# The down-projection's products between the half-size steps, as two matmuls of 256 columns per pass instead of one of 512

### What is the reference?

```python
def swiglu(x, wgu, wd):
    gate, up = jnp.split(x @ wgu, 2, axis=-1)
    return (jax.nn.silu(gate) * up) @ wd

for i in range(DEPTH):
    h = h + 0.5 * swiglu(rms_norm(h, ffn1_norm[i]), ffn1_wgu[i], ffn1_wd[i])
    ...   # attention, chunked gating, cross attention
    h = h + 0.5 * swiglu(rms_norm(h, ffn2_norm[i]), ffn2_wgu[i], ffn2_wd[i])
return rms_norm(h, final_norm)
```

### What does the change do?

`gap` calls a new function that issues each of the three passes twice, once for the first 256 columns and once for the last 256, with the same weights. The order of the passes, the sums, the semaphores and the PSUM banks stay as they are; each half has a weight load of its own. The first and the last chunk go on with 512 columns.

```diff
                     return product(ps[:, bank, :], weights[0], weights[1], hid_hi[:, b, :], hid_lo[:, b, :], first, stop)
 
+                def down_halves(bank, t, weights, first, stop):
+                    b = hid_slot(t)
+                    w_h, w_l = weights
+                    for n, (w, src) in enumerate(((w_h, hid_hi), (w_h, hid_lo), (w_l, hid_hi))):
+                        for half in range(2):
+                            c = slice(half * HS, (half + 1) * HS)
+                            opens = first and n == 0 and half == 0
+                            last = pe.matmul(ps[:, bank, c], w, src[:, b, c], start=opens, stop=stop and n == 2,
+                                             skip_group_check=half == 1)
+                    return last
+
                 def first_chunk():
...
                         a = quarter_at(p, len(tiles)) + t * 256 + (m % 2) * P
-                        last = down_tile(down_bank(c, m), tiles[t], (wn_hi[:, a:a + P], wn_lo[:, a:a + P]),
-                                         t == 0, t == len(tiles) - 1)
+                        last = down_halves(down_bank(c, m), tiles[t], (wn_hi[:, a:a + P], wn_lo[:, a:a + P]),
+                                           t == 0, t == len(tiles) - 1)
                         if t == len(tiles) - 1:
                             last.then_inc(d_done, 1)
```

### What did one profiled run look like?

The page is one execution under the profiler, slowest core; times in us unless marked ns, Lnnn a source line. Parts: engine busy times, 40 slices in busy tenths (PEclk is TensorE's granted clock), DMA queues, the critical chain, the costliest instruction groups (busy, mean ns, idle before and its releaser), DMA issues.

```text
span 2098.5 us, 32639 instructions
## 1 busy us (share of the span) xinstructions
PE 2084.8 (99%) x13143; PEld 1867.3 (89%) x13143; DVE 1645.2 (78%) x2460; ACT 986.8 (47%) x1491; POOL 149.6 (7%) x114
## 2 busy tenths in 40 slices
PE   9999999999999999999999999999999999999998
PEld 7999998889888889999889999988898888999997
DVE  7998886658654789888799988766686458898885
ACT  6444444446433544444454444343464345444442
POOL 0000003100120300000110000030002111000001
PEclk9999999999999999999999999999999999999999
DMA  6333323323231343332233333243233224333321
GB/s 197 101 112 99 103 86 113 124 81 101 96 106 41 92 129 107 118 100 91 75 116 116 106 111 106 66 142 99 81 102 104 77 66 135 91 111 103 100 85 56
DMA packets 268018, 212.14 MB, mean 101 GB/s; under 512 B 7422, under 2 KB 234332, under 8 KB 267868
## 3 DMA queue, kind: packets, MB, share of 16 engines
q1 hardware_dynamic: 264608, 205.55, 31.5%
q10 hardware_dynamic: 3260, 4.51, 0.8%
HBM read 207.93 MB, written 2.10 MB: 100 GB/s over the span
## 4 chain that ended last, share of the span: by engine, by line
PE 98%; ACT 1%; issue 0%; DVE 0%; POOL 0%; POOLq 0%; DVEq 0%; ACTq 0%
PE ps L2004 21%; PE ps L2005 20%; PE ps L2006 20%; PE ps L2220 11%; PE ps L2222 11%; PE ps L2221 11%; PE ps L2493 1%; PE ps L2451 0%; PE ps L2371 0%; PE ps L2561 0%; PE ps L2298 0%; PE ps L2498 0%; PE ps L2025 0%; PE ps L2018 0%; PE ps L2047 0%
## 5 line engine op out<-in xcount | busy, mean ns | idle before, releaser
L2005 PE MATMUL ps<-hid_lo,wn_hi 128*128 128x512 f32 x640 | 251.7, 393 | 0.0
L2004 PE MATMUL ps<-hid_hi,wn_hi 128*128 128x512 f32 x640 | 251.5, 393 | 0.0
L2006 PE MATMUL ps<-hid_hi,wn_lo 128*128 128x512 f32 x640 | 249.0, 389 | 0.0
L1473 DVE SCALAR_TENSOR_TENSOR h<-ps,h 128x512 f32<-128x512 f32 x224 | 153.0, 685 | 31.3 <-PE ps L2006 31.0
L668 ACT ACTIVATE w_hi<-raw 128x2048 fp32r<-128x2048 f32 x61 | 116.8, 1915 | 123.6 <-PE ps L2006 91.4
L2220 PE MATMUL ps<-t_hi,form_hi 128*128 128x256 f32 x576 | 159.6, 277 | 0.0
L2222 PE MATMUL ps<-t_hi,form_lo 128*128 128x256 f32 x576 | 159.6, 277 | 0.0
L2220 PE MATMUL ps<-hn_hi,form_hi 128*128 128x256 f32 x576 | 159.5, 277 | 0.0
L2222 PE MATMUL ps<-hn_hi,form_lo 128*128 128x256 f32 x576 | 159.4, 277 | 0.0
L2222 PE MATMUL ps<-t_hi,more_lo 128*128 128x256 f32 x576 | 159.3, 277 | 0.0
L2221 PE MATMUL ps<-t_lo,form_hi 128*128 128x256 f32 x576 | 159.2, 276 | 0.0
(11 more groups left out here) (344 smaller groups left out, 5975.6 us busy)
## 6 DMA issues: line engine op xcount, KB each, us to landing
sraw<-in_ffn_wgu_dram SPq DMA_DIRECT2D x144, 512.0 KB, 4.9
raw<-in_ffn_wd_dram SPq DMA_DIRECT2D x48, 512.0 KB, 3.8
raw<-in_ffn_wd_dram SPq DMA_DIRECT2D x80, 256.0 KB, 4.1
raw<-in_w_in_dram SPq DMA_DIRECT2D x40, 512.0 KB, 4.4
raw<-in_cross_wkv_dram SPq DMA_DIRECT2D x32, 512.0 KB, 4.0
raw<-in_ffn_wgu_dram SPq DMA_DIRECT2D x30, 512.0 KB, 4.8
raw<-in_w_out_dram SPq DMA_DIRECT2D x16, 512.0 KB, 4.3
raw<-in_cross_wq_dram SPq DMA_DIRECT2D x16, 512.0 KB, 3.8
```

What stands on the lines that cost most here:

```text
L1473: dve.scalar_tensor_tensor(out=h[:, m, :], in0=ps[:, down_bank(c, m), :], scalar=0.5, in1=h[:, m, :], op0=ALU.mult, op1=ALU.add).then_inc( ...
L2004: pe.matmul(dst, a_hi, b_hi, start=start, stop=False)
L2005: pe.matmul(dst, a_hi, b_lo, start=False, stop=False)
L2006: return pe.matmul(dst, a_lo, b_hi, start=False, stop=stop)
```

### What were the times without the change?

| | |
|---|---|
| measured time, median of 3 | 2100.28 us (2099.39 to 2100.61) |
| profiled execution, its span | 2098.5 us |
| TensorE matmuls busy | 2084.8 us, 99% of the span, 13,143 matmuls |
| TensorE weight loads busy | 1867.3 us, 89%, 13,143 loads |
| VectorE, ScalarE, GpSimd busy | 78%, 47%, 7% |
| TensorE's share of the chain that ended last | 98% |
| mean granted TensorE clock | 0.998 of full speed |
| longest single wait of TensorE | 2.8 us |

### Did it help?

The kernel now needs 0.69% more time.

The kernel takes 2114.98 us (median of 5 runs, 2114.23 to 2115.58), against 2100.38 us for the kernel before in the same session: 14.6 us slower, a ratio of 1.0069 with a 95% interval of 1.0058 to 1.008. The profiled execution has a span of 2113.6 us, against 2098.5.

What follows compares the result with a forecast made beforehand. TensorE was taken to bound the half-size steps, busy 240.00 of 240 us; 1,632 x (228.3 - 229.4 ns) = -1.8 us gave 2098.5 us, no change within 0.2%, range 2089 to 2111 us.

Steps and rivals of the forecast that it cites:

- the price of a half: In the gaps, two 256-column halves cost 228.3 ns against 229.4 for one 512-column pass; over 1,632 passes, -1.8 us.
- The way to a slower time: In the gaps, each pass or load costs extra, as in the attention: 10.8 us more, 2111 us; chance of slower 0.22.
- The way to a faster time: Without column-count changes, gap halves at 113.3 ns save 4.4 us, neighbouring steps some more: 2091 us; chance of faster 0.30.
- The rivals on the order and the loads: In the gaps' halves, repeated weights or alternating bank halves, or a load per 256 columns, cost the time: 2115 us at moved addresses.

### Why was the prediction wrong?

**The main cause.** The kernel became 14.6 us slower because the 3,264 halves (matmuls of 256 columns, two for each pass of 512) cost 119.8 ns each, from one start to the next, instead of the 114 that the passes of 256 columns beside them cost, 391.0 us in the trace where the 1,632 passes of 512 columns had cost 375.6. They cost that because of where their operands lie in memory. The down-projection's weights `wn` and its moving tiles `hid` both begin on multiples of 256 bytes. With nothing changed but addresses (the high and low part of the weights 64 and 192 bytes past a multiple of 256, the moving tiles still on one) the same halves cost 113.4 ns, and the kernel took 2092.8 us, a ratio of 0.9961 (0.9946 to 0.9976) to the kernel before. In the other direction, the kernel before with such offsets taken from a weight pair of the half-size steps took 2120.5 us, and those passes went from 114.1 to 119.6 ns.

**What held.** TensorE bounds the stretch and waits for nothing: it is busy for 240.00 of 240 us before and after, at a granted clock of 1.00. The columns did not change and 1,632 passes became 3,264. Whatever a pass cost more went straight to the end: 15.4 us more in the gaps, where the down-projection's products lie, 0.4 us less in the half-size steps around them, 15.1 us between the profiled spans.

**The step that failed: the price of a half.** The sum was 1,632 x (228.3 - 229.4 ns) = -1.8 us, with 228.3 ns as twice the pitch (the distance of two starts) of the half-size steps' passes. Those have the same shape and a load of their own too, but other operands at other addresses. The halves measured 239.6 ns for two, the pass of 512 columns 230.1 ns over the whole trace, and the term is 391.0 - 375.6 = +15.4 us. A pitch was carried from one pair of tiles to another by shape alone. The trace before held the warning: the attention's passes, of the same shape, stood 118 ns apart.

**The way to a slower time** was named from that very row of the attention, as a cost of each pass or each load and not of its columns, worth 10.8 us and 2111 us. The direction and most of the size were right; the reason was not. With the addresses moved, every one of the 3,264 halves had its own load and took 113.4 ns, so neither the pass nor the load costs more as such. The size was short because these operands stand at 120 ns and not at 118, and with it the upper end of the range, 2111 us, lay 4 us under the result.

**The way to a faster time** was that runs of matmuls are slower where the number of columns changes, which the change would end. At the kernel's addresses it ended hardly: three slow passes remain behind each gap instead of four, and the steps' passes went from 689.5 to 689.1 us. With the addresses moved it ended altogether: all halves stand at 113 to 114 ns from the first one, the steps' passes come to 685.5 us, and the time of 2092.8 us is near the 2091 us estimated for that way. So the slow start is not bound to the change of width, since equal widths kept it as long as the addresses stood badly.

**The rivals on the order and the loads** fell. With the halves in the outer loop, so that two of three loads bring other weights and the bank's halves no longer alternate, the kernel took 2115.4 us and a half 119.8 ns. With the addresses moved, order and loads were those of the changed kernel, and the delay was gone. That weights load slowly merely because they begin on a multiple of 256 bytes fell too: with weights and moving tiles both moved by the same 64 bytes the kernel took 2117.9 us, and the halves came to 120 ns from the ninth of a gap on.

**What stays open.** The runs show that the addresses decide, and not the rule behind it. Three settings of the two weight parts past the moving tiles, counted modulo 256, were seen in the halves: 0 and 0 at 120 ns, 64 and 64 at 118, 64 and 192 at 113.4. With the moving tiles alone moved by 192 bytes (the second of these) the kernel took 2111.5 us, so the moving tile's address has a part in it. But in each slow setting the two weight parts lay alike, and in the fast one 128 bytes apart. No run kept the parts 128 bytes apart under halves whose moving tiles had left the multiple of 256, so a rival stands untested: that most of the delay comes from how the two weight parts lie to each other. The attention fits both: with moving tiles at 64 and 192 and both weight parts on a multiple of 256 its passes take 118 ns, with the two turned round a median of 114. No run tested the period of 256 bytes, and which memory part the reads might share is not shown.

With 512 columns it is the other way round. The 288 passes of `wn` outside the gaps took 226.7 ns with both operands on multiples of 256 bytes and 227.6 with both moved by 64 bytes, but 233.3 with the moving tiles alone moved by 192 and 231.9 with the weight parts at 64 and 192. There the distance between the operands counts, and lying alike is cheap. Why the widths differ is open. The kernel before with the weight parts at 64 and 192 took 2102.8 us, a ratio of 1.0011 (1.0002 to 1.0021). Splitting the passes thus costs 14.6 us at the old addresses and saves 9.9 us (2102.8 to 2092.8) at the moved ones.

The Trainium skill, in "TensorE: Matmul & The Clock Gate", section "Step-by-step: what each phase is for", says: "Loading the next tile's weights doesn't steal SBUF read bandwidth from the running matmul." The runs here do not bear out that load and matmul leave each other alone: with one pair of addresses the load's record is 192 ns and the matmul's 283, with another 188 and 276, at a pitch of 119.8 against 113.4 ns. Whether it is read bandwidth that they share is not shown; for the price the measurement decides.

### What carries over to other kernels?

Before the pitch of one matmul is used for another of the same shape, see whether weights and moving operand lie to each other in memory as they do there: 6 ns of 114 were at stake, and 15 us here. When TensorE is the bound and matmuls of a short width get a load each, an offset of the weight tiles of 64 and 192 bytes is worth a trial, as it cost no instruction and turned a loss of 14.6 us into a gain of 7.6. The trial is to be made at the width that is used, since the offsets that helped at 256 columns cost 2.4 us at 512.

### What did the runs show of the hardware that was not expected?

- The pitch of a float32 pass of 256 columns with a load of its own ranged from 113.3 to 120 ns with the operands' addresses alone, at the same clock, order and count.
- At 512 columns a settled pass is cheapest where weights and moving tile lie alike modulo 256 (226.7 and 227.6 ns, against 231.9 to 233.3), at 256 columns it is dearest there (120 ns, against 113.4 to 118).
- A delay at the start of a run of matmuls can die out or stay: passes of 512 columns at the old addresses took 228 to 236 ns for about five passes and then 227, halves at the same addresses stayed at 120 ns to the end of the gap.
- The addresses also decide how the next run begins: behind the slow halves the first three passes of a step took 118 to 120 ns, behind the clear ones none did, worth 3.6 us over the kernel (689.1 against 685.5 us).
